# A cache ring of seven places in a decoder-layer kernel: two of the places lie in the prompt's residual rows, which are loaded again

**Profiler page.** One profiled execution on the slowest core, in us unless ns is written; L12 is line 12 of the kernel. 1 busy time (PEld: TensorE's weight loads), 2 busy tenths in 40 slices (PEclk: granted clock), 3 DMA queues, 4 the chain that ended last, 5 costly groups with the idle time before them and its releaser, 6 DMA issues.

```text
span 890.1 us, 9738 instructions
## 1 busy us (share of the span) xinstructions
PE 755.3 (85%) x3872; PEld 357.9 (40%) x3872; DVE 529.3 (59%) x642; ACT 171.1 (19%) x358; POOL 266.3 (30%) x271
## 2 busy tenths in 40 slices
PE   4989899889999998988988799769999887879720
PEld 1733333234434443333423344435555554545400
DVE  3187977887489997689799922431433222222238
ACT  3210211021122142232311211222111111111002
POOL 2354223524343452322355600011332221222100
PEclk9899899999999997866699789759999999999975
DMA  8999689999989899999989953956999999999643
GB/s 341 372 411 415 247 322 334 410 420 359 362 305 338 325 367 421 418 370 414 418 319 418 422 211 151 413 217 228 408 408 410 409 410 411 410 409 406 273 158 150
DMA packets 67141, 311.80 MB, mean 350 GB/s; under 512 B 12196, under 2 KB 12688, under 8 KB 42007
## 3 DMA queue, kind: packets, MB, share of 16 engines
q1 hardware_dynamic: 39994, 161.11, 45.7%
q0 software_dynamic: 24496, 145.65, 41.7%
q10 hardware_dynamic: 2604, 4.40, 1.3%
HBM read 304.42 MB, written 14.98 MB: 359 GB/s over the span
## 4 chain that ended last, share of the span: by engine, by line
PE 40%; DMA 31%; DVE 20%; issue 5%; SPq 3%; ACT 2%; POOL 1%; POOLq 0%; ACTq 0%; DVEq 0%
PE bank L556 9%; PE bank L976 6%; DMA R_kv<-in_cache_v_dram,kv_index 6%; DVE R_kv L1513 6%; DMA R_kv<-in_w_expert_up_dram 5%; DVE R_sc L1515 5%; PE bank L521 4%; DMA R_kv<-in_cache_k_dram,kv_index 3%; PE bank L811 3%; PE bank L1000 3%; DMA R_w<-in_w_in_dram 3%; DMA R_w<-in_w_expert_up_dram 3%; DMA R_q<-in_w_expert_up_dram 3%; DMA R_cm<-in_w_expert_up_dram 3%; DMA R_cm<-in_w_ada_dram 2%
## 5 line engine op out<-in xcount | busy, mean ns | idle before, releaser
L556 PE MATMUL bank<-R_h,R_w 128*128 128x512 f32 x320 | 145.8, 606 | 0.0
L1515 DVE TENSOR_REDUCE R_sc<-R_kv 128x32 f32<-128x2048 f32 x61 | 139.4, 2286 | 2.1
L2133 POOL DMA_INDIRECT R_kv<-in_cache_k_dram,kv_index x61 | 88.0, 1443 | 163.2 <-DVE R_sc L1515 96.9
L1513 DVE TENSOR_TENSOR R_kv<-R_kv,R_m 128x2048 f32<-128x2048 f32 x53 | 121.3, 2289 | 23.5 <-DMA R_kv<-in_cache_k_dram,kv_index 23.2
L2133 POOL DMA_INDIRECT R_kv<-in_cache_v_dram,kv_index x59 | 67.9, 1152 | 134.9 <-DVE R_sc L1515 82.5
L556 PEld LDWEIGHTS bank<-R_h,R_w 128*128 128x128 f32 x320 | 59.6, 193 | 76.8 <-issue 75.8
L2195 POOL DMA_INDIRECT expert_rows_scratch<-R_h,R_m x32 | 32.3, 1011 | 186.6 <-DVE R_h L1984 186.6
L521 PE MATMUL bank<-R_kv,R_sc 128*8 128x512 f32 x472 | 71.5, 690 | 18.6 <-DMA R_kv<-in_cache_v_dram,kv_index 18.6
L1975 DVE COPY R_h<-bank 128x128 f32<-128x128 f32 x32 | 9.3, 292 | 100.7 <-PE bank L992 100.7
L1979 DVE SCALAR_TENSOR_TENSOR R_h<-bank,R_m 128x512 f32<-128x512 f32 x32 | 24.0, 751 | 72.1 <-PE bank L1000 72.1
L811 PE MATMUL bank<-R_w,R_cm 128*128 128x512 f32 x96 | 46.3, 618 | 1.7 <-issue 1.7
(11 more groups left out here) (376 smaller groups left out, 1249.2 us busy)
## 6 DMA issues: line engine op xcount, KB each, us to landing
R_cm<-in_w_ada_dram SPq DMA_DIRECT2D x19, 1024.0 KB, 10.0
R_kv<-in_w_expert_up_dram SPq DMA_DIRECT2D x13, 1024.0 KB, 23.1
R_kv<-in_w_expert_down_dram SPq DMA_DIRECT2D x13, 1024.0 KB, 22.4
R_w<-in_w_in_dram SPq DMA_DIRECT2D x12, 1024.0 KB, 16.2
R_w<-in_w_ada_final_dram SPq DMA_DIRECT2D x8, 1024.0 KB, 9.8
R_q<-in_w_expert_gate_dram SPq DMA_DIRECT2D x7, 1024.0 KB, 16.1
R_q<-in_w_expert_up_dram SPq DMA_DIRECT2D x7, 1024.0 KB, 23.0
R_q<-in_w_expert_down_dram SPq DMA_DIRECT2D x7, 1024.0 KB, 21.8
```

Of the source, the lines that this page charges most:

```text
L556: last = nc.tensor.matmul(out, l, r, start=(k == 0), stop=(k == KD - 1))
L1513: V.tensor_tensor(keys[:, :, :], keys[:, :, :], spread(q, [P, CH, HW]), ALU.mult).then_inc(S["k_products"], 1)
L1515: V.reduce_sum(scores[:, b, s * CH:(s + 1) * CH, :], keys.rearrange("p r (h d) -> p r h d", h=H), AX.X)\
L2133: pool.indirect_dma_start(kv_flat[ring_slot[g]][:, :], None, k_rows if kind == "k" else v_rows, bass.IndirectOffsetOnAxis(kv_index[:, n:n ...
```

**Timings so far.**

| what | before |
|---|---|
| time, median of 3 runs | 889.55 us (884.94 to 890.27) |
| the profiled execution: time, span | 891.96 us, 890.1 us |
| PE, DVE, ACT, POOL busy, share of the span | 85%, 59%, 19%, 30% |
| DMA moved, mean rate | 311.80 MB, 350 GB/s |
| chain that ended last, shares | PE 40%, DMA 31%, DVE 20%, issue 5% |

**Task.**

```python
def _fox_sample(q, k_new, v_new, logf_new, cache_k, cache_v, cache_logf, page_table):
    k_past = cache_k[page_table].reshape(bsz, past, N_HEADS, HEAD_DIM)
    v_past = cache_v[page_table].reshape(bsz, past, N_HEADS, HEAD_DIM)
...
    s = jnp.einsum('bqhd,bkhd->bhqk', q, k_all).astype(jnp.float32) * (HEAD_DIM ** -0.5)
    s = s + cq - ck
...
    p = jax.nn.softmax(s, axis=-1).astype(v_all.dtype)
    return jnp.einsum('bhqk,bkhd->bqhd', p, v_all)

def _layer(x, c, conv_buf, attend, ...):
    sh1, sc1, ga1, sh2, sc2, ga2 = _adaln(c, w_ada, b_ada, 6)
    h = _rms_norm(x, g_norm1) * (1.0 + sc1) + sh1
    q, k, v, logf, conv_in, gate_b = _mixer_inputs(h, w_in, b_forget)
    attn = attend(q, k, v, logf)
    conv_y, new_buf = _short_conv(conv_in, conv_buf, conv_w)
    x = x + ga1 * _merge_heads(attn, conv_y, gate_b, g_attn_out, g_conv_out, w_out)
    h = _rms_norm(x, g_norm2) * (1.0 + sc2) + sh2
    x = x + ga2 * _hier_moe(h, w_rg, b_rg, w_re, b_re, w_eg, w_eu, w_ed)
```

**Patch.** The ring has seven places from the start: five in R_kv, and two in the rows of the prompt in R_x (elements 0 to 4095 of each partition). The first use of those two waits until the prompt's rows have been turned by TensorE (h_psum). From chunk 103 on the two places lie in R_q instead, as they did from chunk 100 on before. When the last chunk in each of the two R_x places has been used, SyncE loads two of the four row blocks of the prompt again (1 MB each, 2 MB in all), and the first residual sum waits for both. The seven places have semaphores of their own; to make room, five semaphores of other work are merged into three.

```diff
-RING = 5
+HOME = 5
+RING = 7
...
-        places = [(R_kv, i * CH * HW) for i in range(RING)] + [(R_q, i * CH * HW) for i in range(2)]
+        places = [(R_kv, i * CH * HW) for i in range(HOME)] + [(R_x, i * CH * HW) for i in range(2)] \
+            + [(R_q, i * CH * HW) for i in range(2)]
...
-        kv_loaded = [sem(f"kv_loaded{i}") for i in range(RING)] + [S["f_loaded"], qb_loaded[0]]
-        kv_base = [0] * RING + [16 * B, 16 * 3]
+        kv_loaded = [sem(f"kv_loaded{i}") for i in range(RING)]
...
-        WIDE = 100
-
-        ring_slot, ring_turn, ring_prev = [], [], []
-        for g in range(2 * NKV):
-            slot = g % RING if g < WIDE else (g - WIDE - 2) % (RING + 2)
-            same = [i for i in range(g) if ring_slot[i] == slot]
-            ring_slot.append(slot)
-            ring_turn.append(kv_base[slot] // 16 + len(same) + 1)
-            ring_prev.append(same[-1] if same else None)
+        WIDE = 103
+
+        ring_slot = [g % RING for g in range(2 * NKV)]
+        ring_turn = [g // RING + 1 for g in range(2 * NKV)]
+        ring_prev = [g - RING if g >= RING else None for g in range(2 * NKV)]
+        ring_place = [ring_slot[g] + (2 if g >= WIDE and ring_slot[g] >= HOME else 0) for g in range(2 * NKV)]
...
                 dve.wait_ge(S["wo_taken"], 2 * i + 2)
+                if i == 0:
+                    dve.wait_ge(S["x_loaded"], 64)
                 V.tensor_tensor(x_r[0:n, t, :], x_r[0:n, t, :], prod_o[0:n, :], ALU.add).then_inc(S["x1_ready"], 1)
...
                     pool.wait_ge(S["k_used" if before == "k" else "v_used"], i + 1)
-                elif g >= RING:
+                elif g >= HOME:
+                    pool.wait_ge(S["h_psum"], KD + 1)
+                if ring_place[g] >= RING:
                     pool.wait_ge(S["pv_done"], NT * H)
-                pool.indirect_dma_start(kv_flat[ring_slot[g]][:, :], None, k_rows if kind == "k" else v_rows,
+                pool.indirect_dma_start(kv_flat[ring_place[g]][:, :], None, k_rows if kind == "k" else v_rows,
                                         bass.IndirectOffsetOnAxis(kv_index[:, n:n + 1], 0))\
                     .then_inc(kv_loaded[ring_slot[g]], 16)
...
+            for i in range(2):
+                kind, n = kv_seq[max(g for g in range(2 * NKV) if ring_place[g] == HOME + i)]
+                sp.wait_ge(S["k_used" if kind == "k" else "v_used"], n + 1)
+                sp.dma_start(x_r[:, 2 * i:2 * i + 2, :],
+                             x_prompt.rearrange("b (t p) d -> (b p) t d", p=P)[:, 2 * i:2 * i + 2, :]).then_inc(S["x_loaded"], 16)
             sp.wait_ge(S["pv_done"], NT * H)
             sp.wait_ge(S["outs"], 16 * 8)
             sp.wait_ge(S["k_used"], NKV)
```

More of the change, by code:

```diff
@@ L85, in build @@
         R_sc = sb("R_sc", [P, 4096])
-        R_kv = sb("R_kv", [P, RING * CH * HW])
+        R_kv = sb("R_kv", [P, HOME * CH * HW])
         R_w = sb("R_w", [P, 6144])
@@ L273, in build @@
         names = """mod_spread mod_scaled side_turned k_products krow_out wo_part_done ov_held unit_used ada_done consts_ready setup_ready setup_psum
-            c_silu vec_loaded part_ready expand_done diag_ready ht_ready ht_act h_psum xt_evac cols_done
+            c_silu vec_loaded part_ready expand_done diag_ready ht_ready ht_act h_psum xt_evac
             samp_evac samp_done row_evac row_done samp_u samp_g samp_t acc_act acc_dve acc_done
-            krow_evac krow_done side_loaded f_done lf_ready lf_evac crow_evac
-            st_evac sq_ready cn_done cn_sqrt decay_sum tail_done p_ready s_done pt_ready
+            krow_evac krow_done side_loaded f_done lf_ready lf_evac
+            side_evac sq_ready cn_done cn_sqrt decay_sum tail_done p_ready s_done pt_ready
             pt_done o_taken pv_done o_ready mix_ready ot_done tail_evac wo_loaded
@@ L456, in _ @@
                                             ident[:, 32 * j:32 * j + B + 1], start=True, stop=True)
-            last.then_inc(S["cols_done"], 1)
+            last.then_inc(S["setup_psum"], 1)
             turn_x(7)
@@ L521, in value_chunk @@
                     last = nc.tensor.matmul(out[32 * j:32 * j + H, :], scores[:, b, c * CH + j, :],
-                                            kv_ring[ring_slot[g]][:, j, :], start=(c == 0),
+                                            kv_ring[ring_place[g]][:, j, :], start=(c == 0),
                                             stop=(c == NCH - 1))
@@ L698, in conv_rows @@
                 pe.wait_ge(S["acc_dve"], 4)
-                out = take(0, ("crow_evac", 1))
+                out = take(0, ("side_evac", 2))
                 for c in range(C4):
@@ L764, in _ @@
             pe.wait_ge(S["part_ready"], 3)
-            pe.wait_ge(S["st_evac"], 1)
+            pe.wait_ge(S["side_evac"], 1)
             score_pair(0)
@@ L1180, in _ @@
             copy(state_t[:, :, :, :], bank[7][:, 0:C4 * 16].rearrange("p (c b j) -> p c b j", c=C4, b=B))\
-                .then_inc(S["st_evac"], 1)
+                .then_inc(S["side_evac"], 1)
             sample_exp(1)
@@ L1280, in _ @@
                     act.wait_ge(S["side_turned"], 3)
-                    copy(c_rows[:, :], bank[0][0:2 + B, :]).then_inc(S["crow_evac"], 1)
-                    act.wait_ge(S["crow_evac"], 1)
+                    copy(c_rows[:, :], bank[0][0:2 + B, :]).then_inc(S["side_evac"], 1)
+                    act.wait_ge(S["side_evac"], 2)
                     act.wait_ge(S["outs"], 96)
@@ L1485, in _ @@
             last.then_inc(S["diag_ready"], 1)
-            dve.wait_ge(S["cols_done"], 1)
+            dve.wait_ge(S["setup_psum"], 4)
             cols = bank[1][:, 64:64 + 144].rearrange("p (k b) -> p k b", b=B + 1)
@@ L1511, in k_chunk @@
                 q = (q_b[:, b % 2, :] if b else q_b0).rearrange("p (o c) -> p o c", o=1)
-                keys = kv_ring[ring_slot[g]]
+                keys = kv_ring[ring_place[g]]
                 V.tensor_tensor(keys[:, :, :], keys[:, :, :], spread(q, [P, CH, HW]), ALU.mult).then_inc(S["k_products"], 1)
@@ L1643, in sample_taps @@
             def sample_taps():
-                dve.wait_ge(S["st_evac"], 1)
+                dve.wait_ge(S["side_evac"], 1)
                 for j in range(3):
@@ L2050, in sample_residual @@
                 x, ga = rows_s[:, 0, :], rows_s[:, 1, :]
-                dve.wait_ge(S["x_loaded"], 48)
+                dve.wait_ge(S["x_loaded"], 80)
                 dve.wait_ge(yg_loaded[4], 16 * B)
@@ L2137, in _ @@
             pool.wait_ge(S["unit_used"], 6)
-            for n in range(RING):
+            for n in range(HOME):
                 cache_chunk(n)
@@ L2152, in _ @@
             pool.wait_ge(S["q_stored"], 16)
-            for g in range(RING, 2 * NKV):
+            for g in range(HOME, 2 * NKV):
                 kind, n = kv_seq[g]
```

**Outcome.** Faster: a run takes 0.64% less time than it did.

The changed kernel takes 885.29 us (median of 20 runs, 880.75 to 888.29) against 890.46 us before (20 runs, 884.94 to 895.62). The ratio is 0.9936, 95% interval 0.9917 to 0.9954: 5.2 us faster by the medians, 5.7 us by the ratio. The forecast was 878.5 us. The profiled executions took 891.96 us before and 884.48 us after, so differences read from these two traces come out some 2 us larger than those of the medians.

The account below looks back on a forecast made before the run. The prediction took TensorE to bound much of the kernel up to 548 us, and the DMA engines too from 330 us. About 12 us from value waits plus 4 from key waits, less 5 given back, net 11: 878.5 us, range 860 to 893.

Parts of the forecast that it names:

- within 1%: Outcome case for the whole kernel: time within 1% of the kernel before, chance 0.32.
- the likelier one: Outcome case for the whole kernel: faster by over 1%, chance 0.54.
- about 12 us of the value waits as removed: Ring up to 548 us: of TensorE's 18.6 us in ten waits for values, about 12 us would go.
- the lead time of two places: Ring: loads start two chunks sooner, 2 MB or about 5 us at 420 GB/s, more than the longest value wait.
- the head start of 2 MB: Where the DMA is saturated, from 330 us on: only this, about 5 us, can be taken over.
- The reload, forecast as 5 us given back: Prompt's rows loaded again, another 2 MB: about 5 us given back if they fall into a saturated stretch.
- Key waits, forecast as 4 us through VectorE: VectorE waited 23.2 us in twelve waits for keys; 4 us saved from those that delay TensorE.
- The granted clock, left out of the sum: Stall at 330 to 380 us, clock 0.82 then 0.64: a shorter stall may spare some; nothing added.
- The strongest rival, weights held up by about 5 us: Projection stage: deeper cache prefetch delays weights by about 5 us; with late rows, near 900 us; chance of slower 0.14.
- The other half of the rival: First residual sum: reloaded rows arrive about 5 us late; with delayed weights, near 900 us; chance of slower 0.14.

**Why the prediction had the direction right and the size wrong.**

**The outcome and its cause.** The kernel became 5.2 us faster, 885.29 against 890.46 us, where 11 us were forecast. That lies in the stated range, but in the case "within 1%", which had a chance of 0.32, and not in the likelier one. The main cause is that the waits for values, which were to give most of the gain, did not go: TensorE waited 19.3 us for them in place of 20.4. From 330 to 505 us, where 15.9 of the 20.4 us lay, the DMA engines of the changed kernel are saturated (share 1.01 to 1.02, 409 to 420 GB/s), and there these waits are now 18.3 us. That bytes set the time in that part is shown from one side: with 4 MB more of copies there, for which no engine waits, the kernel took 12.8 us more and the value waits from 440 to 505 us rose from 10.1 to 19.3 us. What gain there is comes from bytes moved while the engines had time to spare, less the prompt's rows, which have to be loaded a second time.

**The step that failed: "about 12 us of the value waits as removed".** It was 1.1 us. The forecast took the lead time of two places, about 5 us, to cover any wait of up to 4.0 us. Before 330 us this held: the waits fell from 4.5 to 1.0 us. From 330 to 440 us they stayed at 8.2 us and from 440 to 505 us they rose from 7.7 to 10.1 us. In the first of these two the median from issue to landing of a chunk in R_kv rose from 11.4 to 16.3 us (values) and from 12.7 to 15.0 us (keys): a load issued earlier took longer to land. The forecast itself said that where the DMA is saturated only the head start of 2 MB, about 5 us, can be taken over; it then added up the waits as if this did not hold.

**How the gain does come about.** From 95 to 140 us the DMA share rose from 0.75 to 0.86, and from 50 to 330 us the mean rate from 353 to 363 GB/s: 10 GB/s over 280 us are 2.8 MB more by 330 us, and 6.7 us at 419 GB/s. TensorE had little of this yet: it was idle 4.7 in place of 8.1 us from 140 to 190 us, but at the end of the input projection, at 331.1 us before, it was ahead by only 1.6 us. The lead opened behind that, in the saturated part, which had 4.3 MB less to move up to the end of the prompt's attention: there it was 13.0 us. Then the reload took part of it back, and part of the reload went into idle time of the engines, since from 440 to 480 us the share was 0.91 before and 1.01 after.

The bytes can be added up. From 50 to 505 us the changed kernel moved 174.25 MB against 168.77, so 5.5 MB more; less 2.1 MB of the reload, 3.4 MB are left, or 8.1 us at 419 GB/s. The spans of the profiled executions differ by 7.4 us. The same sum gives 7.8 us for the seven places without the reload (measured 7.2), 2.1 us with the two places joining at chunk 40 of 128 (0.6), and 0.4 us the other way for the reload alone in the kernel before (1.8 us faster in that trace). So the account holds to within some 2 us and is not finer than that.

With the two places joining only at chunk 40 the kernel took 888.21 us, ratio 0.9979 in place of 0.9936, so the early part is worth about 3.8 of the 5.7 us. The two intervals overlap slightly, and the late joining brings a wait of its own for weights (3.3 us near 233 us), so this is not a clean price.

**The reload, forecast as 5 us given back: about right.** Without it the changed kernel took 881.21 us, ratio 0.9888, so 4.3 us less; added alone to the kernel before, it made that 2.8 us slower (1.0032, interval 1.0002 to 1.0061). In the traces the part from the end of the prompt's attention to the last residual sum takes 135.4 us with the reload and 131.1 without it; in the kernel before, where the engines had time to spare (share 0.91 from 440 to 480 us, a stretch that the rows of the forecast leave out), the reload added 1.4 us to 129.2. Each measure alone is near the noise. With the ring and no reload the gain is 10 us (0.9888), against 16 us forecast before the 5 given back.

**Key waits, forecast as 4 us through VectorE.** They fell by 11.1 us, from 23.2 to 12.1, and 10.0 of it from 330 to 440 us. What that was worth by itself was not isolated. So the sum of the forecast had one term far too large and another perhaps too small, and its total says little about either.

**The granted clock, left out of the sum.** From 330 to 440 us it rose from 0.73 to 0.80, and TensorE's busy time over the whole kernel fell by 11.6 us (755.3 to 743.7) while the span fell by 7.4. With seven places the clock did not set the time: from the end of the input projection to that of the prompt's attention TensorE was busy 80.7 us (clock 0.84) with the places joining at chunk 40, 82.9 us (0.82) in the changed kernel and 88.4 us (0.76) with the output projection's weights cut to 16 of 128 partitions, and the part took 96.2, 94.9 and 94.4 us. A shorter busy time came back as idle time, and the other way round. With five places it took 106.3 us at a clock of 0.73 (104.5 us at 0.72 with the reload added); that a higher clock alone would not have shortened it there was not tested.

**The strongest rival, weights held up by about 5 us: it came, at 4.3 us, and the sum had no term for it.** In the stretch from 50 to 95 us the projection's weights landed after 21.0 us in place of 17.2 (16.6 with the two places joining later), and TensorE waited 4.9 us for them in place of 2.8; a second wait, of 2.2 us near 229 us, was new. Together that is 7.1 us in place of 2.8. The Trainium skill, in "DMA: Bandwidth & Descriptors", section "Issuing engines are not separate DMA queues", says that DMAs from the sync, scalar and GpSimd queues run on the same 16 engines and interleave. The trace agrees: weights issued by SyncE land 3.8 us later when GpSimd has two more chunks in flight. The waits were not enough to make the kernel slower, but how much of the missing gain they account for is open. The other half of the rival, rows that come too late for the first residual sum, did not happen: the trace shows no such wait.

**What stays open.** No run has the early depth without the delay of the weights; the one with places joining at chunk 40 still waited 5.7 us for them. Nor is it shown whether the saturated part would shorten in proportion to bytes taken away: cutting the output projection's weights by 3.5 MB gave 883.01 us (0.9910, interval 0.9882 to 0.9939), but the DMA engines stayed just as busy, so the run does not answer it.

**What to carry to other kernels.**

Before waits are added up as what a deeper ring will save, look at the DMA share beside them. Where it was full here, a load issued earlier took longer to land and the waits stayed; the gain was what the new places could bring in while the engines had time to spare, less every byte that the change added. So price such a ring by megabytes moved in stretches with DMA time to spare, and not by the waits inside a full one. And look for what else the earlier loads hold up: here it was the weights of the projection.

**What the runs showed of the hardware.**

Taking bytes out of a load by partitions need not free the DMA engines: with the weight loads cut from 128 to 16 partitions the rate from 380 to 440 us was 370 GB/s at a share of 1.03, against 409 at 1.02. And in the stretch from 440 to 505 us a DRAM-to-DRAM copy that nothing waits for cost 3.2 us for each MB (a MB here is 2^20 bytes), more than the 2.5 us that 419 GB/s would make of a MB loaded.
